# An encoder layer with two attentions on one core: six probability scalings moved to VectorE, first scores, reciprocals and square sums reordered

**Trace summary.** The page is one execution under the profiler, slowest core; times in us unless marked ns, Lnnn a source line. Parts: engine busy times, 40 slices in busy tenths (PEclk is TensorE's granted clock), DMA queues, the critical chain, the costliest instruction groups (busy, mean ns, idle before and its releaser), DMA issues.

```text
span 1677.8 us, 18424 instructions
## 1 busy us (share of the span) xinstructions
PE 1586.8 (95%) x7740; PEld 917.2 (55%) x7740; DVE 558.8 (33%) x784; ACT 349.6 (21%) x551; POOL 75.4 (4%) x89
## 2 busy tenths in 40 slices
PE   9999999999999899999999998998998998998997
PEld 8888887888788788873333323323332332333233
DVE  4534323734886633342122022121221221220313
ACT  5422222633356422220000000000000000000000
POOL 1200001400005100000100000000000000000000
PEclk9999999999999999999999999999999999999999
DMA  9432332233310542278999999999999999999999
GB/s 301 133 101 79 105 100 59 55 100 101 101 51 1 207 152 100 70 321 338 428 415 433 428 434 430 434 431 432 432 431 433 430 434 429 434 431 433 430 427 339
DMA packets 83094, 478.99 MB, mean 285 GB/s; under 512 B 19520, under 2 KB 33472, under 8 KB 69344
## 3 DMA queue, kind: packets, MB, share of 16 engines
q1 hardware_dynamic: 81680, 475.11, 69.9%
q0 software_dynamic: 1072, 2.77, 0.8%
q10 hardware_dynamic: 288, 0.34, 0.1%
HBM read 473.07 MB, written 6.03 MB: 286 GB/s over the span
## 4 chain that ended last, share of the span: by engine, by line
PE 73%; DMA 23%; DVE 2%; ACT 1%; issue 1%; POOL 0%; DVEq 0%; SPq 0%; ACTq 0%; POOLq 0%
PE ps L1888 17%; DMA ring_pair<-w_up 14%; PE ps L1561 11%; PE ps L1563 11%; PE ps L1562 11%; DMA ring_pair<-w_gate 8%; PE ps L1871 7%; PE ps L1853 3%; PE ps L1825 2%; PE ps L1673 2%; PE ps L1741 1%; DMA ring_pair<-w_down 1%; PE ps L1720 1%; PE ps L1730 1%; DVE y L1421 1%; PE ps L1839 1%
## 5 line engine op out<-in xcount | busy, mean ns | idle before, releaser
L1888 PE MATMUL ps<-ring_pair,xeT 128*64 128x512 f32 x1968 | 454.3, 610 | 57.2 <-DMA ring_pair<-w_gate 30.0
L1888 PEld LDWEIGHTS ps<-ring_pair,xeT 128*64 128x64 f32 x1968 | 144.8, 140 | 358.9 <-issue 292.4
L1871 PE MATMUL ps<-ring_pair,hidT 128*64 128x512 f32 x944 | 205.8, 593 | 0.1
L1563 PE MATMUL ps<-w_hi,actT_lo 128*128 128x512 f32 x509 | 198.2, 389 | 0.0
L1562 PE MATMUL ps<-w_lo,actT_hi 128*128 128x512 f32 x509 | 198.1, 389 | 0.0
L1561 PE MATMUL ps<-w_hi,actT_hi 128*128 128x512 f32 x505 | 197.9, 392 | 0.0
L1112 DVE TENSOR_TENSOR w_lo<-w_raw,w_hi 128x2048 fp32r<-128x2048 f32 (+1 forms) x55 | 125.0, 2272 | 194.8 <-ACT w_hi L854 194.8
L854 ACT ACTIVATE w_hi<-w_raw 128x2048 fp32r<-128x2048 f32 (+1 forms) x56 | 105.4, 1882 | 187.1 <-PE ps L1563 181.7
L1421 DVE TENSOR_TENSOR y<-y,ps 128x1024 f32<-128x1024 f32 x64 | 77.8, 1221 | 199.6 <-PE ps L1853 199.6
L1871 PEld LDWEIGHTS ps<-ring_pair,hidT 128*64 128x64 f32 x944 | 75.7, 137 | 121.0 <-issue 117.4
L1056 ACT ACTIVATE hid<-ps 128x512 f32<-128x512 f32 x15 | 9.0, 597 | 511.4 <-PE ps L1888 511.4
(11 more groups left out here) (250 smaller groups left out, 1573.1 us busy)
## 6 DMA issues: line engine op xcount, KB each, us to landing
ring_pair<-w_gate SPq DMA_DIRECT2D x28, 4096.0 KB, 19.0
ring_pair<-w_up SPq DMA_DIRECT2D x26, 4096.0 KB, 20.8
ring_pair<-w_down SPq DMA_DIRECT2D x26, 4096.0 KB, 20.7
w_raw<-w_in SPq DMA_DIRECT2D x31, 1024.0 KB, 5.3
w_raw<-w_out SPq DMA_DIRECT2D x16, 1024.0 KB, 5.0
ring_pair<-w_up SPq DMA_DIRECT2D x8, 2048.0 KB, 16.6
ring_pair<-w_down SPq DMA_DIRECT2D x8, 2048.0 KB, 20.9
ring_pair<-w_gate SPq DMA_DIRECT2D x7, 2048.0 KB, 12.1
```

Of the source, the lines that this page charges most:

```text
L1563: mm = pe.matmul(out, a_lo, hi[:, k, :], start=False, stop=kk == ch["nk"] - 1)
L1871: mm = pe.matmul(ps[64 * n:64 * n + 64, 2 + h, :], hidT[:, 2 * (a % 2) + k, 64 * (a // 2):64 * (a // 2) + 64], w[:, k, 1024 * h + 512 * n: ...
L1888: mm = pe.matmul(ps[64 * half:64 * half + 64, m // 4, :], xeT[:, b, c, 64 * n:64 * n + 64], w[:, c, 512 * half:512 * half + 512], start=m ...
```

**Starting point.**

- time, median of 3 runs: 1681.19 us (1679.96 to 1682.82)
- profiled execution: 1679.59 us, span 1677.8 us
- TensorE busy: 1586.8 us (95%)
- VectorE, ScalarE, GpSimd busy: 558.8, 349.6, 75.4 us (33, 21, 4%)
- chain that ended last: TensorE 73%, DMA 23%, VectorE 2%, ScalarE 1%
- GpSimd's scalings of the probabilities (L824): 64, of 802 ns on average
- DMA: 478.99 MB, 285 GB/s on average

**Computes.**

```python
# x: two requests (prompt and sample), each (1, 256, 2048); all float32; NA and MLA have 8 heads of 128
def hybrid_layer(x, ...):
    xn = rmsnorm(x, norm1_g)
    q_na, k_na, v_na, q_lat, kv_lat, k_pe = split(xn @ w_in)
    # NA: neighbourhood attention on a 4 x 64 token grid, window 4 x 16, learned position bias
    out_na = softmax(rms(q_na) @ rms(k_na).T * 128**-0.5 + bias) @ v_na
    # MLA: dense attention, queries and keys from low-rank latents plus a rotary part
    q = rms(q_lat) @ w_q_up;  kv = rms(kv_lat) @ w_kv_up
    out_mla = softmax(q_mla @ k_mla.T * 192**-0.5) @ v_mla
    h = x + concat(rms(out_na), rms(out_mla)) @ w_out
    # 16 experts, each takes its 32 best tokens of each request
    return h + expert_choice_swiglu(rms(h), w_router, w_gate, w_up, w_down)
```

**Change tried.** Units 0, 13 and 14 of each attention are scaled by VectorE, right behind their reciprocal, instead of by GpSimd. The first two units' scores of the first attention are begun one block (12 matmuls) sooner in the last value piece, and the scores of units 2, 3 and 4 wait only for the PSUM banks whose evacuation they need, not for all four. The reciprocals of the first units stand ahead of the evacuations (first attention) or of the third maximum (second attention). The square sums of the second attention's output are split: the first request's at piece `OUT0`, the second's at `OUT0 + 1`, on VectorE behind the evacuation; the token sums and the root that follow move from `OUT0 + 2` to `OUT0 + 3`.

```diff
@@ -247,6 +247,7 @@
         out_ready = sem("out_ready")
         rden_ready = sem("rden_ready")
         probs_scaled = sem("probs_scaled")
+        probs_scaled_dve = sem("probs_scaled_dve")
         heads_summed = sem("heads_summed")
         tokens_summed = sem("tokens_summed")
         ones_set = sem("ones_set")
@@ -508,6 +509,17 @@

         NU = 2 * HEADS

+        SCALED_BY_DVE = (0, 13, 14)
+
+        def scaled_count(u, by_dve):
+
+            return sum((n % NU in SCALED_BY_DVE) == by_dve for n in range(u + 1))
+
+        def scaled_cols(u, i):
+
+            row = p_sb[u % 2][:, i, :]
+            return on_grid(row)[:, :, near(i)] if u < NU else row
+
         def evac_dst(ch, t):
             if ch["kind"] == "v":
                 return ch["dst"][:, t, ch["at"]:ch["at"] + 512]
@@ -815,19 +827,21 @@
                 pool.dma_start(cut[h:h + HEADS // 2].rearrange("h r q k -> q (h r) k"),
                                b.rearrange("q h r c -> q (h r) c")).then_inc(bias_saved, 16)

-            def scale_probs(first, cols):
+            def scale_probs(first):

                 for u in range(first, first + NU):
+                    if u - first in SCALED_BY_DVE:
+                        continue
                     pool.wait_ge(rden_ready, u + 1)
                     for i in range(2):
-                        v = cols(p_sb[u % 2][:, i, :], i)
+                        v = scaled_cols(u, i)
                         pool.tensor_scalar(v, v, rden[:, u, i:i + 1], None, ALU.mult).then_inc(probs_scaled, 1)

-            scale_probs(0, lambda row, i: on_grid(row)[:, :, near(i)])
+            scale_probs(0)
             pool.wait_ge(bias_used, NU)
-            pool.wait_ge(probs_scaled, 2 * NU)
+            pool.wait_ge(probs_scaled, 2 * scaled_count(NU - 1, False))
             pool.memset(kpe_low[ROPE:P, :].bitcast(F32), 0.0).then_inc(rope_padded, 1)
-            scale_probs(NU, lambda row, i: row)
+            scale_probs(NU)

             pool.wait_ge(acc_done, NT * NCH)
             for t in range(NT):
@@ -940,9 +954,9 @@
                     if first and s <= 8:
                         take_turn(mix_turns[(s - 1) // 4], ((s - 1) % 4,))

-            def square_heads(o, key):
-
-                for g in range(NREQ):
+            def square_heads(o, key, requests):
+
+                for g in requests:
                     if g:
                         act.wait_ge(heads_summed, 1 if key == "na" else 2)
                     else:
@@ -992,7 +1006,7 @@
                 if p == chunk_last[NA_AFTER] + 1:
                     act.wait_ge(out_ready, NU)
                     act.wait_ge(pv_done, NU)
-                    square_heads(o_naT, "na")
+                    square_heads(o_naT, "na", range(NREQ))
                 for c in norms.get(p, []):
                     norm(c)
                 for i in within.get(p, []):
@@ -1001,8 +1015,10 @@
                     root(ROOTS["na"], NT)
                     take_turn(mix_turns[2])
                     take_turn(mix_turns[3])
-                    square_heads(o_mlaT, "mla")
-                if p == OUT0 + 2:
+                    square_heads(o_mlaT, "mla", (0,))
+                if p == OUT0 + 1:
+                    square_heads(o_mlaT, "mla", (1,))
+                if p == OUT0 + 3:
                     root(ROOTS["mla"], NT)
                 if q["last"] and q["c"] == NA_AFTER:
                     exponentials(0, 0, 1.0, False)
@@ -1200,9 +1216,9 @@
                         else:
                             dve.tensor_scalar(tn["dst"][b], src, tn["gain"][b], None, ALU.mult).then_inc(turn_dve, 1)

-            def sum_heads(key):
-
-                for g in range(NREQ):
+            def sum_heads(key, requests):
+
+                for g in requests:
                     dve.wait_ge(sq_done, SQ[norm_index[key] - 1] + g + 1)
                     dve.tensor_reduce(o_squares[:, SEQ * g:SEQ * g + SEQ],
                                       scratch[:, :].rearrange("p (h n) -> p n h", h=HEADS), AX.X, ALU.add)\
@@ -1240,6 +1256,11 @@
             def invert(u):
                 dve.wait_ge(exp_done, 2 * u + 2)
                 dve.reciprocal(rden[:, u, :], den[:, u, :]).then_inc(rden_ready, 1)
+                if u % NU in SCALED_BY_DVE:
+                    dve.wait_ge(rden_ready, u + 1)
+                    for i in range(2):
+                        v = scaled_cols(u, i)
+                        dve.tensor_scalar(v, v, rden[:, u, i:i + 1], None, ALU.mult).then_inc(probs_scaled_dve, 1)

             def attend(first, o):
                 def maxima(s):
@@ -1248,12 +1269,15 @@
                     else:
                         biased_max(s)

-                for s in range(0 if first else 2, 3):
-                    maxima(s)
+                if first:
+                    maxima(0)
+                    maxima(1)
+                    invert(first)
+                maxima(2)
+                if first:
+                    invert(first + 1)
                 for s in range(NU + 1):
-                    if s == 0:
-                        invert(first)
-                    if s + 1 < NU:
+                    if 1 <= s < NU - 1:
                         invert(first + s + 1)
                     if s + 3 < NU:
                         maxima(s + 3)
@@ -1285,7 +1309,7 @@
                 if 1 <= p < NP - 1:
                     split_lo(p + 1)
                 if p == chunk_last[NA_AFTER] + 1:
-                    sum_heads("na")
+                    sum_heads("na", range(NREQ))
                 for c in norms.get(p, []):
                     norm(c)
                 for c in ropes.get(p, []):
@@ -1296,14 +1320,18 @@
                     root_out("na", 0)
                     take_turn(mix_turns[2])
                     take_turn(mix_turns[3])
-                    sum_heads("mla")
-                if p == OUT0 + 2:
+                    sum_heads("mla", (0,))
+                if p == OUT0 + 3:
                     root_out("mla", 1)
                 if q["last"] and q["c"] == NA_AFTER:
                     biased_max(0)
                     biased_max(1)
+                    invert(0)
+                    invert(1)
                 if q["last"]:
                     evacuate(q["c"])
+                if p == OUT0 + 1:
+                    sum_heads("mla", (1,))
                 for what, i in after.get(p, []):
                     if what == "turn":
                         take_turn(i)
@@ -1540,12 +1568,11 @@
                     if k == q["nk"] - 1:
                         for i in within.get(p, []):
                             do_turn(i)
-                    if k == 1 and p in (OUT0, OUT0 + 2):
-                        sum_tokens((p - OUT0) // 2)
-                    if k == q["nk"] - 1:
-                        if p == chunk_last[NA_AFTER]:
-                            na_scores(0)
-                            na_scores(1)
+                    if k == 1 and p in (OUT0, OUT0 + 3):
+                        sum_tokens((p - OUT0) // 3)
+                    if k == q["nk"] - 2 and p == chunk_last[NA_AFTER]:
+                        na_scores(0)
+                        na_scores(1)
                     if kk == 1 and c == KPE + 1:
                         fold_halves()
                     for t in (1, 2, 3, 0) if kk == 0 and c == KPE + 1 else range(NT):
@@ -1689,9 +1716,8 @@
                 h, g = u // NREQ, u % NREQ
                 if u == 0:
                     wait_turned_out(pe, chunks[NA_AFTER - 2]["turns"][-1] + 1)
-                if u == 2:
-                    for t in range(NT):
-                        wait_evacuated(pe, NA_AFTER, t)
+                for t in {2: (2,), 3: (0,), 4: (1, 3)}.get(u, ()):
+                    wait_evacuated(pe, NA_AFTER, t)
                 if u >= 3:
                     pe.wait_ge(bias_used, u - 2)
                 for i in range(2):
@@ -1722,7 +1748,10 @@
                     mm.then_inc(score_done, 1)

                 def turn_probs(u):
-                    pe.wait_ge(probs_scaled, 2 * u + 2)
+                    if u % NU in SCALED_BY_DVE:
+                        pe.wait_ge(probs_scaled_dve, 2 * scaled_count(u, True))
+                    else:
+                        pe.wait_ge(probs_scaled, 2 * scaled_count(u, False))
                     if u - first >= 2:
                         pe.wait_ge(pT_ready, u - 1)
                     for k in range(2):
```

**Outcome.** Faster: a run takes 0.68% less time than it did.

The changed kernel takes 1670.32 us (median of 4, 1669.1 to 1671.36) against 1682.01 us (median of 4): ratio 0.9932, interval 0.9915 to 0.9949, that is 8.6 to 14.3 us less. The two medians differ by 11.7 us. The profiled execution after has a span of 1669.5 us.

The account below looks back on a forecast made before the run. TensorE was taken to set the pace up to the expert stage, each stall removed coming off the end. Terms 5.3 + 3.1 + 1.0 + 0.6 + 0.3 = 10.3 us gave 1670.9 us, range 1667.5 to 1676.5.

Parts of the forecast that it names:

- The output projection: First column block: moving the second square-sum reduction behind the evacuation removes a 3.8 us wait and 1.5 us of slow clock: 5.3 us.
- The first attention's start: Waits of 1.0 and 2.1 us plus 1.6 us of slow clock go, 4.7 us; less 1.6 us given back: 3.1 us.
- The price set against it: First attention's start: unit 2 still goes through exponential, reciprocal and two GpSimd scalings at 0.8 us; 1.6 us given back.
- The bias transfers: First attention: 48 issues take 26.77 us, start on the second unit's bias use, about as much sooner as the scores; should keep up.
- The second attention's start: 1.6 us of waits there; unit 1's scalings stay on GpSimd, so only 1.0 us was counted.
- The ends of both attentions: About 0.3 us at the first attention's end; 0.6 us from the second's two waits before units 13 and 14.
- the loads of the experts' weights follow TensorE's progress: Ahead of the experts: weight loads follow TensorE, so each microsecond of stall removed takes one off the end.

**Why the prediction of 1670.9 us was near, and which of its steps missed.**

**The main cause.** TensorE stood idle ahead of the expert stage, and its clock fell for some microseconds after two of the idle times; the change removes most of both, and what it removes there comes off the end. From before to after, the stages up to the first expert's hidden product shrank by 11.36 us, and the medians differ by 11.7 us (interval 8.6 to 14.3). Half of it is the order of VectorE's program in the output projection, 5.5 us: with the square sums split and nothing else, the kernel took 1676.5 us against 1682.4. The other half is the two attentions, 3.6 and 2.2 us: with their changes alone it took 1677.3 us, again against 1682.4.

**The output projection: forecast 5.3 us, measured 5.5.** The step was that the evacuation which TensorE waited for stood behind a 3.83 us reduction in VectorE's program (with a split of weights between them), and that the wait of 3.8 us also cost 1.5 us of clock. Both sizes held: from the end of the second attention to the second half of the first output block it took 20.87 us instead of 24.86, and from there to the first expert's hidden product 211.98 instead of 213.48. That the clock fell because TensorE idled was shown by filling the old wait with 15 small matmuls and changing nothing else: VectorE and the loads were as busy in the 3.5 us behind it, the granted clock there stayed at 1.00 instead of 0.56, and by the router, which stands ahead of the experts, 1.43 of the 1.5 us had come back. The Trainium skill says of this, in "TensorE: Matmul & The Clock Gate", section "What's actually happening": "the default state is throttled, and activity releases the throttle". This case's traces agree: 0.56 after 3.85 us of idleness, 1.00 after the same wait filled but for its last 0.53 us.

**The first attention's start: forecast 3.1 us, measured 3.9.** The waits of 1.0 and 2.1 us and the slow clock of 1.6 us after them went, 4.7 us; that much was read rightly. The price set against it, two GpSimd scalings of 0.8 us in front of unit 2's transposition, was too high: unit 2 came 2.77 us behind unit 1, 0.87 us more than the 1.90 us of the steady units. And it isn't VectorE's scaling of unit 0 that brings the gain: with all scalings back on GpSimd unit 2's transposition came 15.02 us behind VectorE's last split of weights ahead of the attention, to the hundredth as in the changed kernel (before: 18.89). What brings it is order. In the changed kernel's profile VectorE has the reciprocal of unit 0 done 5.1 us ahead of the transposition instead of 1.5, and GpSimd would have had time:

```profile
280.49 0.17 DVE L1258 RECIPROCAL rden<-den 128x2 f32<-128x2 f32 x1
280.69 0.52 DVE L1263 TENSOR_SCALAR probs<-probs,rden 128x160 f32<-128x160 f32 x2
...
285.77 0.60 PE L1759 MATMUL ps<-const,probs 128*128 128x128 f32 x4
```

Beginning the scores 12 matmuls sooner is worth 0.7 us of it: with them back in the old place the first attention took 43.51 us instead of 42.77. With the scores in the old place the reciprocal still ended 3.1 us ahead of the transposition, the wait of 2.1 us for the scalings and the slow clock stayed away, and the wait for the evacuations was 0.82 us instead of 1.0. So the remaining 3.2 us go for the most part with the reciprocals' place ahead of the evacuations; what the waits for single PSUM banks add was not separated.

**The bias transfers: forecast to keep up, and they don't.** This step failed; the sum had nothing for it. Each head's bias comes in 8 transfers, and a head has two units. The argument was that the transfers keep up because they start on the second unit's use of its bias, which comes sooner with the scores. That holds for the 8 transfers of head 2 only. Those of head 3 wait for unit 3's use, whose scores come behind the evacuations as before. VectorE (first and last line) and the queue of SyncE in the changed kernel:

```profile
286.36 0.48 DVE L1242 SCALAR_TENSOR_TENSOR na_scores<-ps,na_bias 128x320 f32<-128x320 f32 x1
...
292.91 0.49 DVE L1242 SCALAR_TENSOR_TENSOR na_scores<-ps,na_bias 128x320 f32<-128x320 f32 x1 [1.08 <-DMA na_bias<-rpb_cut]
```

```profile
279.97 20.23 SPq L699 DMA_DIRECT2D na_bias<-rpb_cut  x34
...
SPq L699 <- DVE na_scores L1242: 3.2, 1, 3.2
```

The transfers, first those of head 2, begin at 279.97 us instead of 281.93. Unit 3 uses its bias at 286.36 us, against 286.62 before, while the transpositions of units 2 to 4 come 3 us sooner; unit 6, the first of head 3, then waits 1.08 us, and the reciprocal of unit 5, which stands behind it in VectorE's program, is late with it. From unit 2 to unit 12 the changed kernel took 19.78 us, the kernel before 18.92. Without the transfers of heads 2 to 7, whose units then add other heads' biases, it took 18.98 us and the first attention 42.03 us instead of 42.77. So 0.7 to 0.9 us of the gain go back here in this execution; with the attentions' changes alone, the same code, these units took 20.41 us, so the loss differs between executions. The Trainium skill states, in "DMA: Bandwidth & Descriptors", section "Anatomy of one DMA — SWDGE (gpsimd) path", that a semaphore wait happens on the issuing sequencer before dispatch. The trace agrees for SyncE's queue: its wait for that use of the bias is 3.2 us, with the transfers of head 3 behind it.

**The second attention's start: forecast 1.0 us, measured 1.6.** Unit 1's scalings do stay on GpSimd, but they start 5.45 us behind the first score instead of 7.1. Most of that is order, unit 0's reciprocal ahead of the third maximum: with all scalings on GpSimd, unit 0's first, unit 1's still started at 5.75 us. VectorE's share is small: with all on GpSimd 0.29 us of the 1.6 are lost.

**The ends of both attentions: forecast 0.3 and 0.6 us, measured 0.6 and 0.6.** No scores are left to fill TensorE's time around the transpositions of units 13 and 14, and here the engine counts: with these scalings on GpSimd the ends are 0.91 and 0.60 us longer than in the changed kernel. VectorE needs 0.62 us for a unit's two scalings of 128x256, GpSimd 1.82 us.

**The sum.** Forecast 10.3 us. Measured: 3.87 at the first attention's start, -0.86 between its units 2 and 12 and 0.59 at its end; 1.60 and 0.59 at the second's start and end; 5.49 in the output projection and 0.08 in the projections between; together 11.36 us. The terms of the two starts, the first attention's end and the output projection came out larger than forecast by 0.8, 0.6, 0.3 and 0.2 us, and the loss at the bias transfers, not counted, offset 0.9. That the time came within 0.6 us of the forecast is in part luck: this loss, put at nothing, hid about half of the 1.9 us of gain that was sized too small, and the forecast started from 1681.19 us, where the kernel before had a median of 1682.01 beside the changed one.

The step that the loads of the experts' weights follow TensorE's progress, so that its lead reaches the end, held as far as the noise lets it be seen. SyncE issued the same load 10.59 us sooner, kernel before first, as much as the changed kernel reached the first expert's hidden product sooner (781.39 us instead of 791.99):

```profile
746.66 0.33 SPq L637 DMA_DIRECT2D ring_pair<-w_up  x1
```

```profile
736.07 0.33 SPq L649 DMA_DIRECT2D ring_pair<-w_up  x1
```

The time from the first expert on lay between 885.5 and 888.1 us in eight profiles without following the lead. That spread of 2.6 us is the main reason why two single executions (1669.5 and 1677.8 us of span) show 8.3 us and the medians 11.7.

**What to carry to other kernels.**

When the busiest engine waits for a short operation, look at what stands ahead of that operation in its own engine's program: moving a 3.8 us reduction behind one evacuation was worth nearly as much as all the work on two attentions, and the slow clock after the wait was over a quarter of it. Ask of a moved operation whether its place or its engine brings the gain: VectorE's faster scaling gave 1.8 us, 1.5 of them at the last units, where nothing was left to hide GpSimd's. And when a stage's start moves, follow each chain that feeds it to the event that releases it; a transfer released by an event that did not move becomes the next wait.

**What the runs showed of the hardware.**

Two waits of 1.0 and 2.1 us, 1.3 us of matmuls between them, were enough for TensorE's clock to fall; the wait of 1.6 us at the second attention's start left it at 1.00 in the following window of 37 us. How long the clock stays down differs between executions of the same program part. The first attention's start with the square sums split alone:

```profile
288.50:292.30 3.80, 3.76 (x15) 3.54 (x16) 1.09 (x3) 2.10 (x7) 2.21 (x4) 0.50 0.25 46
292.30:296.00 3.70, 3.70 (x20) 3.39 (x19) 1.84 (x5) 1.96 (x9) 1.79 (x3) 0.75 0.03 5
```

0.50 over 3.80 us is the lower of the two levels, 1.2 GHz, throughout; with 0.75 in the next window this cost 1.9 + 0.9 = 2.8 us, where the profile of before has 0.57 over 3.80 us and 1.00 behind it, 1.6 us. That accounts for the 47.52 and 46.37 us of the same code.

The clock also fell in a place that no kernel here changes, and only in some executions: at the router, ahead of the experts. There the kernel runs six small matmuls to keep TensorE busy. They took 1.58 us at a clock of 1.00 in five of the eight profiled executions and 2.25 to 2.80 us in three, with 0.59 to 0.71 over 4 us, behind the same waits. TensorE's progress up to the first expert lost 0.2 to 0.6 us by it.

Of elementwise operations with one input the Trainium skill says, in "GPSIMD Engine Reference", section "Engine selection", that on GpSimd "1-input is roughly line-rate". Here the measurement decides otherwise: scaling by one factor per partition took 0.91 us for 128x256 in float32 on GpSimd (1.82 us for two) against 0.31 us on VectorE (0.62 us for two), a factor of 2.9.
